# Modulation scale summed along rows on VectorE, and eight column groups opened during the first loads

**Profile.** How to read it: one execution, slowest core, us unless ns; L and a number is a source line. 1 busy time by engine, 2 the same in 40 slices (tenths; PEclk the granted TensorE clock), 3 DMA queues, 4 the chain that set the end, 5 groups by cost and what they waited for, 6 DMA issues and landing times.

```text
span 2553.4 us, 53522 instructions
## 1 busy us (share of the span) xinstructions
PE 2520.4 (99%) x21292; PEld 2429.7 (95%) x21292; DVE 1688.6 (66%) x2216; ACT 1280.6 (50%) x1825; POOL 59.7 (2%) x120
## 2 busy tenths in 40 slices
PE   6999999999999999999999999999999999999999
PEld 3788989899999999999999999999999999999999
DVE  3488967866666666558656655554866666777667
ACT  2387655644444444446555544444644444444445
POOL 0010000000000000000100000000000000000000
PEclk9999999999999999999999999999999999999999
DMA  9999878476766666664555555555455555555554
GB/s 400 395 365 338 311 266 298 137 232 229 226 225 226 225 224 192 188 195 154 186 163 165 166 181 181 188 181 185 141 196 185 179 195 190 187 188 185 187 182 141
DMA packets 136609, 547.36 MB, mean 214 GB/s; under 512 B 15312, under 2 KB 15568, under 8 KB 124080
## 3 DMA queue, kind: packets, MB, share of 16 engines
q1 hardware_dynamic: 126288, 474.08, 56.2%
q0 software_dynamic: 9760, 68.94, 7.3%
q10 hardware_dynamic: 448, 2.75, 0.3%
HBM read 543.59 MB, written 2.12 MB: 214 GB/s over the span
## 4 chain that ended last, share of the span: by engine, by line
PE 92%; DVE 3%; DMA 3%; ACT 2%; issue 1%; DVEq 0%; SPq 0%; ACTq 0%
PE bank L1942 20%; PE bank L1943 20%; PE bank L1944 20%; PE bank L2133 8%; PE bank L2134 8%; PE bank L2135 8%; DMA ada_pre<-in_ada_first 3%; DVE tap_sum L1335 1%; DVE w_lo L1158 1%; PE bank L2001 1%; PE bank L2025 1%; PE bank L2027 1%; PE bank L2026 1%; ACT w_hi L573 1%; PE bank L1988 1%
## 5 line engine op out<-in xcount | busy, mean ns | idle before, releaser
L1158 DVE TENSOR_TENSOR w_lo<-raw,w_hi 128x1024 fp32r<-128x1024 f32 x836 | 1014.7, 1224 | 654.6 <-ACT w_hi L573 652.8
L573 ACT ACTIVATE w_hi<-raw 128x1024 fp32r<-128x1024 f32 x836 | 874.8, 1057 | 792.1 <-PE bank L1944 446.2
L1942 PE MATMUL bank<-h_hi,w_hi 128*128 128x258 f32 (+1 forms) x2576 | 730.6, 284 | 1.2 <-DVE tg L1545 0.8
L1943 PE MATMUL bank<-h_lo,w_hi 128*128 128x258 f32 (+1 forms) x2576 | 727.0, 282 | 0.0
L1944 PE MATMUL bank<-h_hi,w_lo 128*128 128x258 f32 (+1 forms) x2576 | 726.9, 282 | 0.0
L1942 PEld LDWEIGHTS bank<-h_hi,w_hi 128*128 128x128 f32 x2576 | 485.0, 188 | 4.6 <-issue 3.2
L1943 PEld LDWEIGHTS bank<-h_lo,w_hi 128*128 128x128 f32 x2576 | 485.0, 188 | 0.5 <-issue 0.2
L1944 PEld LDWEIGHTS bank<-h_hi,w_lo 128*128 128x128 f32 x2576 | 485.0, 188 | 0.0
L2133 PE MATMUL bank<-hid_hi,w_hi 128*128 128x256 f32 x1280 | 353.5, 276 | 0.0
L1942 PE MATMUL bank<-h_whole_hi,w_hi 128*128 128x256 f32 x1280 | 353.5, 276 | 0.0
L2134 PE MATMUL bank<-hid_lo,w_hi 128*128 128x256 f32 x1280 | 353.3, 276 | 0.0
(11 more groups left out here) (276 smaller groups left out, 3451.7 us busy)
## 6 DMA issues: line engine op xcount, KB each, us to landing
raw<-in_w_in SPq DMA_DIRECT2D x208, 512.0 KB, 4.3
raw<-in_w_ffn_up SPq DMA_DIRECT2D x176, 512.0 KB, 4.3
ada_raw<-in_ada_w POOLq DMA_DIRECT2D x64, 1024.0 KB, 7.8
raw<-in_w_gate SPq DMA_DIRECT2D x88, 512.0 KB, 4.2
raw<-in_w_up SPq DMA_DIRECT2D x88, 512.0 KB, 3.6
raw<-in_w_down SPq DMA_DIRECT2D x88, 512.0 KB, 4.2
raw<-in_w_ffn_down SPq DMA_DIRECT2D x88, 512.0 KB, 4.4
ada_pre<-in_ada_first SPq DMA_DIRECT2D x32, 1024.0 KB, 10.6
```

The costliest lines, as they stand in the source:

```text
L573: act.activation(w_hi[:, slot], raw[:, slot], ACT.Copy).then_inc(hi_ready, 1)
L1158: dve.tensor_tensor(w_lo[:, slot], raw[:, slot], fp(w_hi[:, slot]), ALU.subtract).then_inc(lo_ready, 1)
L1942: pe.matmul(dst, wh, x_hi(kt), start=first and k == 0, stop=False)
L1943: pe.matmul(dst, wh, x_lo(kt), start=False, stop=False)
```

**Timings so far.**

| what | us or share |
|---|---|
| median of 3 runs | 2555.62 (2554.37 to 2555.68) |
| the profiled execution | 2555.57, its span 2553.4 |
| TensorE matmul busy | 2520.4 (99%) |
| VectorE busy | 1688.6 (66%) |
| ScalarE busy | 1280.6 (50%) |
| `ada_pre` loads on the critical chain | 3% of the span |
| mean granted TensorE clock | 0.997 |

**Task.**

```python
c_act = silu(c)                                   # (1, 2048)
mod = c_act @ ada_w + ada_b                       # ada_w: 2048 x 12288
sh1, sc1, g1, sh2, sc2, g2 = split(mod, 6)
h = rms_norm(x, mix_pre_g) * (1.0 + sc1) + sh1
proj = h @ w_in                                   # 2048 x 5120: q, k, v, a, g
u = causal_depthwise_conv(a * sigmoid(g), conv_w, conv_b)     # 31 taps
u = silu(layer_norm(u, conv_ln_g, conv_ln_b))
y = concat([attention(q, k, v), u]) @ w_out
x = x + g1 * rms_norm(y, mix_post_g)
...
x = x + g2 * rms_norm(swiglu_ffn(h, w_gate, w_up, w_down), ffn_post_g)
... # second block: no modulation
```

**Modification.** The 16 channel tiles of the scale part are no longer multiplied on TensorE. The host lays that part of `ada_w` out with output channels on partitions (`first_parts`), TensorE spreads `c_act` once over all partitions (`c_row`), and VectorE multiplies one 1 MB tile by it and sums along the row (`scale_tile`), for one tile of 128 channels at a time. The shift part stays on TensorE. Pieces of the two kinds are mixed in the order of `KINDS`. Eight groups of `w_in` are opened instead of six, in seven of the eight banks between the pieces and in the last bank after them. The taps of the convolution move (10 on VectorE and 20 on ScalarE, of 8 and 22), the rows that TensorE multiplies become 36 of 64 (33 before), the softmax's division in the first block moves from VectorE to ScalarE, and the steps at which convolution and rows run are set anew.

```diff
...
-ADA_HEADS = (range(9), (0, 6), (0, 6), (5, 7, 9, 11))
+ADA_HEADS = (range(10), (0, 3, 6, 9), (0, 3, 6, 9), (7, 10))
 ADA_HEADS_ROWS = (1, 2, 2, 1)
-ADA_HEADS_ADDED = ((), (2, 4, 8, 10), (2, 4, 8, 10), ())
-OPEN = 6
-LOAD_AFTER = {1: 1, 2: 2, 3: 3, 5: 4, 6: 5}
-USE_AFTER = {1: 0, 2: 1, 3: 2, 5: 3, 7: 4}
-ADA_OUT = (0, 2, 5, 8, 9)
-ADA_ADDED = range(9, 22, 2)
-SUMMED = [a for a in range(4 * KT) if KT < a < 2 * KT and a % 4 > 1 or a >= 3 * KT - len(ADA_ADDED)]
+OPEN = 8
+OPEN_BANK = (5, 4, 2, 3, 0, 1, 6, 7)
+KINDS = "SSCSCSCC" * 3 + "SSSSCCCC"
+NTH = [KINDS[:i].count(KINDS[i]) for i in range(len(KINDS))]
+ADA_OUT = (5, 8)
+ADA_ADDED = (2, 4, 6, 8, 10, 12, 14, 16, 18, 20, 21, 22)
+SUMMED = [a for a in range(2 * KT + 2, 4 * KT) if a not in (2 * KT + 4, 2 * KT + 6)]
 TIMED = [a for a in range(4 * KT) if a not in SUMMED]
-SUMMED_3 = sum(a < 2 * KT for a in SUMMED)
 SUMMED_4 = sum(a < 3 * KT for a in SUMMED)
-ACT_TAPS = 22
+ACT_TAPS = 20
 DVE_TAPS = CONV_K - 1 - ACT_TAPS
 CONV_STEPS = 4 * DVE_TAPS + ACT_TAPS
-CONV_OPS = (0, 0, 0, 0, 1, 1, 4, 4, 4, 3, 4, 3, 4, 4) + (3,) * 12 + (2, 1, 1, 1, 1, 1, 3, 1, 1, 1, 1, 2) * 2 + (2,) * 4 + (0,) * 8
-CONV_UNITS = (0, 0, 0, 0, 0, 2, 1, 2, 1, 2, 1, 2, 1, 2, 1, 1, 2, 1, 1, 1, 1, 2, 1, 1, 2, 1, 0, 1, 0, 0, 1,
-              1, 0, 1, 0, 1, 0, 1, 1, 0, 0, 1, 0, 1, 1, 0, 1, 0, 1, 1, 0, 1, 1, 0, 0, 0, 0, 0, 0, 0, 0, 0)
-CONV_BEGIN = {4: 0, 20: 1}
+CONV_OPS = (0, 0, 0, 0, 1, 2, 3, 3, 3, 4, 3, 4, 3, 4, 3, 4, 3, 4, 2, 2, 3, 2, 2, 4, 2, 2, 3, 2,
+            2, 4, 2, 2, 3, 2, 2, 4, 2, 2, 3, 2, 2, 4, 2, 2, 3, 3, 2, 2, 2, 0, 0, 0, 0, 0, 0, 0)
+CONV_UNITS = (0, 0, 0, 0, 0, 2, 1, 1, 1, 1, 2, 1, 1, 1, 1, 1, 1, 1, 1, 1, 1, 0, 2, 0, 0, 2, 1, 1,
+              1, 1, 0, 1, 1, 1, 1, 0, 1, 1, 1, 0, 2, 0, 1, 1, 1, 1, 0, 1, 0, 0, 0, 0, 0, 0, 0, 0)
+SOFT_STEPS = 1 + 2 + 1
+CONV_BEGIN = {4: 0, 22: 1}
 W_OUT_ORDER = [(j, 0) for j in range(3)] + [(j, q) for j in range(3) for q in (2, 3)] + [(j, 1) for j in range(3)] \
     + [(j, q) for j in range(3, 8) for q in range(4)]
...
 
-                sp.wait_ge(pre_used, i + 1)
+                if i >= 4:
+                    sp.wait_ge(pre_used if KINDS[i - 4] == "S" else tile_used, NTH[i - 4] + 1)
                 sp.dma_start(ada_pre[:, i % 4], ada_first[i]).then_inc(pre_loaded[i % 4], 16)
 
...
                 for n in range(8):
                     pre(8 * q + n)
-                    if n in LOAD_AFTER:
-                        opened(q - 1, LOAD_AFTER[n])
-                opened(q, 0)
-            for g in range(1, OPEN):
+                    if 0 < n < 7:
+                        opened(q - 1, n)
+                if q < 3:
+                    opened(q, 0)
+            for q in range(3):
+                opened(q, 7)
+            for g in range(8):
                 opened(3, g)
...
-            gp.wait_ge(ada_sum, 8)
+            gp.wait_ge(ada_sum, 4)
+            gp.wait_ge(tile_used, KT)
...
             for n in range(4):
                 act.activation(sq_four[:, n], xt[:, 4 * n:4 * n + 4, SB], ACT.Square).then_inc(four_squared, 1)
-            copy_first(0, 0)
+            for n in range(4):
+                act.wait_ge(c_spread, n + 1)
+                act.activation(c_row[:, 512 * n:512 * n + 512], bank[:, n, :], ACT.Copy).then_inc(c_copied, 1)
             root(SEQ, (four_summed, 1))
-            copy_first(0, 1)
+            copy_first(0)
+            h_tiles(0, (0, 1, 2))
             convert()
...
+            h_tiles(0, (3,))
+            for q in (1, 2):
+                for _ in range(4):
+                    convert()
+                copy_first(q)
                 for _ in range(2):
                     convert()
-                copy_first(q, 0)
-                for _ in range(3):
-                    convert()
-                copy_first(q, 1)
-                convert()
-                h_quarter(q)
+                h_tiles(q, (0, 1, 2))
+                convert()
+                h_tiles(q, (3,))
+            for _ in range(3):
+                convert()
+            copy_first(3)
+            for k in range(4):
+                convert()
+                h_tiles(3, (k,))
...
+                if n in (3, 7) and sm is sm1:
+                    act.wait_ge(soft, inverted.next(SOFT_STEPS))
+                    for rows, o, w, j in exp_tiles:
+                        act.activation(sm[0:rows, o:o + w], sm[0:rows, o:o + w], ACT.Copy, scale=rs[0:rows, j:j + 1])\
+                           .then_inc(p_ready, 1)
...
+            def scale_tile(kt):
+
+                i = [n for n in range(len(KINDS)) if KINDS[n] == "C"][kt]
+                dve.wait_ge(pre_loaded[i % 4], 16 * (i // 4 + 1))
+                dve.tensor_tensor_reduce(out=ada_pre[:, i % 4], in0=ada_pre[:, i % 4], in1=c_row[:, :], scale=1.0,
+                                         scalar=0.0, op0=ALU.mult, op1=ALU.add,
+                                         accum_out=mod[:, 1, kt:kt + 1]).then_inc(tile_used, 1)
+                dve.wait_ge(tile_used, kt + 1)
+                dve.tensor_scalar(coef[:, 3, kt:kt + 1], mod[:, 1, kt:kt + 1], adab[:, KT + kt:KT + kt + 1], 1.0, ALU.add, ALU.add)\
+                   .then_inc(coef_first, 1)
+                dve.wait_ge(coef_first, 2 * kt + 1)
+                dve.tensor_tensor(coef[:, 0, kt:kt + 1], coef[:, 3, kt:kt + 1], g_mix1[:, kt:kt + 1], ALU.mult)\
+                   .then_inc(coef_first, 1)
+
+            def y_tile(kt):
+
+                dve.wait_ge(coef_first, 2 * kt + 2)
+                shift_term(kt)
+
+            def h_low(kt):
+                h_rest(kt, SB, mod[:, 0])
...
-            scale_quarter(0)
+            dve.wait_ge(c_copied, 4)
+            scale_tile(0)
+            scale_tile(1)
+            inverse(SEQ)
+            y_tile(0)
+            y_tile(1)
+            scale_tile(2)
+            y_tile(2)
+            finish_first(0)
+            for k in range(3):
+                h_low(k)
             convert()
-            h_quarter(0)
-            for q in range(1, 4):
-                for _ in range(3):
-                    convert()
-                scale_quarter(q)
-                for _ in range(3):
-                    convert()
-                h_quarter(q)
+            scale_tile(3)
+            y_tile(3)
+            h_low(3)
+            for q in (1, 2):
+                convert()
+                scale_tile(4 * q)
+                y_tile(4 * q)
+                convert()
+                convert()
+                scale_tile(4 * q + 1)
+                y_tile(4 * q + 1)
+                convert()
+                convert()
+                scale_tile(4 * q + 2)
+                y_tile(4 * q + 2)
+                convert()
+                finish_first(q)
+                scale_tile(4 * q + 3)
+                y_tile(4 * q + 3)
+                convert()
+                for k in range(4):
+                    h_low(4 * q + k)
+            for _ in range(3):
+                convert()
+            scale_tile(12)
+            y_tile(12)
+            convert()
+            finish_first(3)
+            scale_tile(13)
+            y_tile(13)
+            h_low(12)
+            convert()
+            h_low(13)
+            scale_tile(14)
+            y_tile(14)
+            convert()
+            h_low(14)
+            scale_tile(15)
+            y_tile(15)
+            convert()
+            h_low(15)
...
@@ -1430,7 +1482,7 @@
                 dve.wait_ge(p_exp, exped.next(n))
                 dve.reciprocal(rs[0:rows, 0:n], rs[0:rows, 0:n]).then_inc(soft, 1)
                 dve.wait_ge(soft, soft_n.next())
-                for o, w, j in tiles:
+                for o, w, j in tiles if sm is not sm1 else ():
                     dve.tensor_scalar(sm[0:rows, o:o + w], sm[0:rows, o:o + w], rs[0:rows, j:j + 1], None, ALU.mult)\
                        .then_inc(p_ready, 1)
...
-            def piece(i):
-
-                q, second, pc = i // 8, i // 4 % 2, i % 4
+            def piece(p):
+
+                i, q, pc = [n for n in range(len(KINDS)) if KINDS[n] == "S"][p], p // 4, p % 4
                 pe.wait_ge(pre_loaded[i % 4], 16 * (i // 4 + 1))
                 if q and pc == 0:
-                    pe.wait_ge(pre_mod, 2 * q - 1 + second)
+                    pe.wait_ge(pre_mod, q)
                 for r in range(4):
                     kt = 4 * pc + r
-                    mm = pe.matmul(bank[32 * r:32 * r + 32, B_V if second else B_P, :],
+                    mm = pe.matmul(bank[32 * r:32 * r + 32, B_V, :],
                                    cact[:, kt:kt + 1].to_broadcast([128, 32]), ada_pre[:, i % 4, 512 * r:512 * r + 512],
                                    start=pc == 0, stop=pc == 3)
...
-            for n in range(8):
+            for n in range(4):
+                for k in range(4):
+                    mm = pe.matmul(bank[:, n, 128 * k:128 * k + 128],
+                                   cact[:, 4 * n + k:4 * n + k + 1].to_broadcast([128, 128]), ident[:, :], start=True, stop=True)
```

(191 more changed lines are left out.)

**Forecast.** Prediction: full DMA and TensorE nearly tie from 60 to 118 us, then TensorE alone sets the pace. Gain 6.7 us, less 3.6 for rows, plus about 0.6, some 4 us saved: 2551.5 us, range 2545 to 2559.

**Effect.** Run time stayed within half a per cent, up by 0.43%.

The changed kernel took 2566.92 us (median of 5 runs, 2565.17 to 2569.02) where the kernel before took 2555.68 us (5 runs, 2554.37 to 2556.8): a ratio of 1.0043, with a 95% interval of 1.0029 to 1.0058. It is 11.2 us slower. The profiled execution has a span of 2564.9 us, against 2553.4.

A forecast was written before the change was run, and what follows sets the result against it.

The forecast's parts named there:

- VectorE pays nothing that ends the time: Opening: 16 scale tiles at about 2.35 us add 38 us to a stretch where VectorE was busy under half; no cost.
- the opening gives 6.7 us: Opening, at about 122 us: TensorE would have finished some 20.3 weight halves against 18 before, worth 6.7 us.
- modulation rows alone: Behind the opening: three more rows on TensorE give back 3.6 us, one summing of rows less returns about 0.6.
- The prediction's own way to a slower kernel: Opening's last quarter: subtractions held behind scale tiles not landed, TensorE starves, about 6 us lost beyond the gain, 2562 us; chance 0.20.
- The bytes stay: Opening: loads keep their bytes; 21 halves instead of 18 load ahead of the last piece, which lands 3.75 us later.
- The idle loading expected at the start: Start: another 3 us of idle DMA, as the first scale tile's sum waits for the spread of c, blocking the queue.

**Why the prediction was wrong.**

The prediction was 2551.5 us, 4 us faster, in a range of 2545 to 2559 us. The kernel took 2566.92 us against 2555.68.

**The main cause.** Two steps of the prediction failed. It held that VectorE pays nothing that ends the time, so that the opening gives 6.7 us; the opening gave 2.3 us. And it priced everything behind the opening by its modulation rows alone, at 3.0 us; the heads and the output projection lost 10.9 us. Both are counted in weight halves of 24 matmuls: TensorE is 2.3 us ahead of the kernel before at the 25th half and 8.6 us behind at the 105th. The second step is the larger, and it is the main cause of the slowdown.

The traces put the 10.9 us together. TensorE's waits in that stretch grew by 8.0 us, from 2.3 to 10.3: it waits 6.1 us for the softmax instead of 1.1, and new are 1.3 us for the rows that VectorE sums and 1.1 us for the sigmoid of the gates. It lost 1.5 us at the lower clock behind one of the waits, and 1.4 us to more rows.

The larger part is a matter of placement. With two of ScalarE's convolution steps moved away from between the exponentials and the division, and nothing else, the kernel took 2562.47 us; with two of TensorE's modulation rows moved in addition from the heads to steps where TensorE waits for the softmax, 2559.87 us. By these medians that is 7.0 of the 11.2 us; in the one profiled execution of each kernel it is 5.1 us at the 105th half. What is left was not tried by itself.

**The opening was to give 6.7 us.** The prediction counted the halves that TensorE would have done when the last piece lands. The freed work was there (the pieces on TensorE fell from 38.8 to 18.8 us), and TensorE was 9.7 us ahead at the 17th half. But at the 25th, from where TensorE again runs nearly without gaps, 2.3 us were left. The step that failed is the sentence that VectorE pays nothing that ends the time. It weighed VectorE's busy time, which did fit in: 43.2 of 58 us from 60 to 118 us after the change. But VectorE works through its instructions in order, and at the end of the opening each subtraction stands behind a tile's sum. The timeline of VectorE after the change shows the last three rounds:

```profile
114.13 2.28 DVE L1296 CUSTOM_DVE_ANT_0 ada_pre<-ada_pre,c_row 128x2048 f32<-128x2048 f32 x1
...
117.70 1.22 DVE L1171 TENSOR_TENSOR w_lo<-raw,w_hi 128x1024 fp32r<-128x1024 f32 x1
118.84 0.48 DVE L1240 SCALAR_TENSOR_TENSOR h_lo<-y,mod,h_hi 128x256 fp32r<-128x256 f32 x1
119.23 2.29 DVE L1296 CUSTOM_DVE_ANT_0 ada_pre<-ada_pre,c_row 128x2048 f32<-128x2048 f32 x1
...
122.41 1.22 DVE L1171 TENSOR_TENSOR w_lo<-raw,w_hi 128x1024 fp32r<-128x1024 f32 x1
123.54 0.48 DVE L1240 SCALAR_TENSOR_TENSOR h_lo<-y,mod,h_hi 128x256 fp32r<-128x256 f32 x1
123.94 2.29 DVE L1296 CUSTOM_DVE_ANT_0 ada_pre<-ada_pre,c_row 128x2048 f32<-128x2048 f32 x1
...
127.11 1.22 DVE L1171 TENSOR_TENSOR w_lo<-raw,w_hi 128x1024 fp32r<-128x1024 f32 x1
```

One subtraction comes every 4.7 us, and TensorE needs 2.9 us for a half: it waits 1.7 to 1.8 us each time. These three waits and one of 0.5 us before them make 5.7 of the 7.4 us that go from the 17th to the 25th half; about 1 us more is a piece of the shift that TensorE still multiplies there, where before all pieces were done. With the tiles summed over half their columns the lead at the 25th half was 7.8 us, near the forecast, and the time 2561.82 us. The prediction's own way to a slower kernel was close to this: subtractions held behind scale tiles, and a time of 2562 us. But it had them held by tiles that have not landed. The sums waited only 1.2 us for loads in all; it was their own 2.3 us apiece that held the subtractions. And by itself this took 4.4 us from the gain and did not turn it into a loss. The chance of 0.20 that the prediction gave to a slower kernel rested on this path; the loss came mainly by another.

**The bytes stay.** The prediction said that the loads, not TensorE, set when the last piece lands, and this was right. The loads ran at 416 to 417 GB/s from 28 to 118 us; the last piece was issued at 110.1 us instead of 104.7, 5.4 us later where the forecast had 6.75 for its landing. With half of each scale tile left unloaded, on top of the sums over half the columns, the time fell by another 9.8 us to 2552.01 us. Only then was TensorE 17.5 us ahead at the 25th half, near the 20 us that were freed. The idle loading expected at the start, 3 us, measured about 2: the first 28 us moved 345 GB/s instead of 376, and 28 x 31 / 417 is 2.1 us.

**Three rows more, one sum less, were to cost 3.0 us.** By the trace they cost 1.4 us: the rows' matmuls were busy for 36.7 us instead of 34.3, those of the sums for 1.1 instead of 2.1. But the count was not what mattered: rows moved from the output projection, where TensorE waits for the softmax and a row is free, to the heads, where each costs 1 us.

**What the prediction left out.** It gave the heads no price beyond the rows. The new order of ScalarE's work put 5.4 us of convolution between the softmax's exponentials and its division; TensorE waited 3.0 us, and then worked at half clock, 4.5 us in all. At the first head of the output projection it came without the two rows that stood there before, and waited 2.9 us. The diff showed both: the begin of the second convolution half at step 22, in the step of the exponentials, and the rows gone from the projection's first steps. Giving the division back to VectorE is no way out by itself: with that part alone undone the kernel took 2565.74 us, hardly less, as TensorE waited instead at a later head and, in the profiled execution, 3.8 instead of 1.3 us for the summed rows.

**What to carry to other kernels.**

Work taken off the busiest engine is worth only what the next limit leaves: where loads are full and another engine's queue alternates between the work that feeds the first and the work moved to it, find the pace of that queue (here 4.7 us a round against 2.9) before counting the freed time. When work moves to an in-order engine, read what stands directly between a value and its next use; five microseconds of filler in the wrong step cost 4.5 us here, more than the 2.3 us that the opening gained. Filler for a busy engine belongs in the steps where it waits anyway, and a change that moves such filler must be priced by place, not by count.

**What the runs showed of the hardware.**

A short wait can cost TensorE more than its length. Windows of the kernel after, around its wait of 3.0 us for the softmax's division (PE, PEld, DVE, ACT, POOL busy, then the granted clock):

```profile
226.00:229.00 3.00, 3.00 (x30) 2.56 (x23) 0.00 (x0) 3.00 (x8) 1.04 (x2) 1.00 0.76 238
229.00:232.00 3.00, 0.45 (x4) 0.25 (x3) 0.22 (x1) 3.00 (x8) 0.00 (x0) 1.00 1.00 410
232.00:236.00 4.00, 3.58 (x18) 3.58 (x19) 4.00 (x6) 1.69 (x3) 0.00 (x0) 0.60 0.78 271
```

After a stretch in which TensorE was busy for 0.45 of 3 us, the granted clock was 0.60 of full speed over 4 us, that is, mostly at the lower of its two levels (1.2 of 2.4 GHz), and 18 matmuls began where 34 did in the same window of the kernel with the two convolution steps moved, which has no such wait. Counted in weight halves, the delay against the kernel before grew from 2.9 us at the 49th to 4.4 us at the 51st, so the low clock cost 1.5 us. With the convolution steps moved, and so without the wait, both went: the delay is 4.7 us less at the 51st half and at the 55th. The Trainium skill, page "TensorE: Matmul & The Clock Gate", section "What's actually happening", says that the clock has these two levels and follows how busy the engine has been; the trace agrees for this wait.

It does not happen each time. At the first head of the output projection TensorE waits 2.9 us in the changed kernel and 2.8 us with the convolution steps moved. First the changed kernel, behind the stretch from 364 to 368 us in which TensorE was busy for 1.13 of 4 us; then the other, with its wait:

```profile
368.00:372.00 4.00, 4.00 (x36) 3.04 (x34) 3.43 (x3) 1.88 (x3) 0.00 (x0) 1.00 0.91 315
```

```profile
360.00:364.00 4.00, 1.16 (x10) 0.96 (x10) 3.41 (x7) 3.61 (x9) 0.53 (x1) 1.00 0.64 160
364.00:368.00 4.00, 4.00 (x25) 3.87 (x27) 3.46 (x2) 0.31 (x1) 0.24 (x1) 0.57 0.87 351
```

Nearly the same wait left the granted clock at full speed once, and the other time it fell to 0.57 over 4 us; between the 85th and the 87th half this kernel lost 1.5 us that the changed kernel did not lose. What decides between the two, no run here shows. The lower level also stands in the opening: from 28 to 60 us the mean granted clock was 0.84, with TensorE idle for 9.0 of 32 us, where before it was 0.95 with 5.8 us idle. What that cost was not measured.

Some of the difference between the profiled executions arises in code that did not change. At 1192 to 1200 us the clock was 0.58 where the kernel before had 0.79 at the same work, and of the growth of the delay from 8.6 us at the 105th half to 10.3 us at the 834th, 1.3 us arise there. The execution with the division back on VectorE shows the same 1.3 us, those with the convolution steps moved do not. As one execution of each kernel was profiled, it is not shown how much of the 11.2 us this makes, nor whether the change causes it.
